# Angles, decays and masks moved to other places and engines, conv tiles loaded ahead of own rows, own keys and values in one pass

**Profiler page.** How to read it: one execution, slowest core, us unless ns; L and a number is a source line. 1 busy time by engine, 2 the same in 40 slices (tenths; PEclk the granted TensorE clock), 3 DMA queues, 4 the chain that set the end, 5 groups by cost and what they waited for, 6 DMA issues and landing times.

```text
span 588.6 us, 8148 instructions; the slowest of 8 cores (586.9 to 588.6 us)
## 1 busy us (share of the span) xinstructions
PE 574.6 (98%) x3280; PEld 500.7 (85%) x3280; DVE 411.8 (70%) x604; ACT 267.4 (45%) x410; POOL 249.1 (42%) x130
## 2 busy tenths in 40 slices
PE   7999989999999999999999999999999999999995
PEld 6889868888888888889988998889988988989974
DVE  2479986999999722664964877446695695695773
ACT  4688932321111222546251965454556265274253
POOL 3795034533222434229763013310572471562553
PEclk8999999999999999999999999999999999999999
DMA  7996301222223332388276544444555555555401
GB/s 229 332 329 202 129 24 39 104 73 71 73 71 99 117 117 98 116 193 300 72 207 226 174 146 143 144 144 152 193 193 179 183 191 192 185 179 187 171 1 71
DMA packets 25572, 89.02 MB, mean 151 GB/s; under 512 B 2848, under 2 KB 4128, under 8 KB 25408
## 3 DMA queue, kind: packets, MB, share of 16 engines
q1 hardware_dynamic: 25536, 88.51, 46.3%
HBM read 87.45 MB, written 1.05 MB: 150 GB/s over the span
## 4 chain that ended last, share of the span: by engine, by line
PE 83%; DVE 7%; ACT 3%; DMA 3%; SPq 2%; issue 1%; POOL 1%; POOLq 0%; DVEq 0%; ACTq 0%
PE ps L569 18%; PE ps L474 16%; PE ps L573 9%; PE ps L481 8%; PE ps L844 5%; PE ps L843 5%; PE ps L850 5%; DVE wraw_r L1157 3%; PE ps L495 3%; PE ps L500 3%; PE ps L494 3%; DMA res<-in_x_own 3%; PE ps L590 2%; PE ps L787 2%; ACT whi L887 1%
## 5 line engine op out<-in xcount | busy, mean ns | idle before, releaser
L438 POOL TENSOR_TENSOR wraw_r<-wraw,whi 128x1024 fp32r<-128x1024 f32 x48 | 127.2, 2669 | 163.1 <-ACT whi L887 163.1
L1157 DVE SCALAR_TENSOR_TENSOR wraw_r<-wraw,table,whi 128x512 fp32r<-128x512 f32 (+1 forms) x112 | 125.9, 1183 | 20.6 <-ACT whi L887 20.4
L569 PE MATMUL ps<-whi,chunk_reg_r 128*128 128x512 f32 x448 | 125.3, 401 | 1.8 <-DVE rope_reg L1239 1.8
L569 PEld LDWEIGHTS ps<-whi,chunk_reg_r 128*128 128x128 f32 x448 | 84.2, 190 | 22.0 <-DVE rope_reg L1239 2.2
L887 ACT ACTIVATE whi<-wraw,table 128x512 fp32r<-128x512 f32 (+1 forms) x112 | 78.1, 776 | 7.7 <-DMA wraw<-in_tiles 7.5
L573 PE MATMUL ps<-wraw_r,chunk_reg_r 128*128 128x512 f32 x224 | 71.0, 398 | 0.0
L887 ACT ACTIVATE whi<-wraw 128x1024 fp32r<-128x1024 f32 x64 | 65.4, 1057 | 9.3 <-DMA wraw<-in_tiles 9.2
L392 POOL TENSOR_TENSOR rope_reg<-rope_reg 128x512 f32<-128x512 f32 x16 | 20.7, 1295 | 101.9 <-DVE rope_reg L1239 93.9
L945 ACT ACTIVATE chunk_reg_r<-chunk_reg 128x1024 fp32r<-128x1024 f32 x14 | 14.8, 1059 | 106.7 <-DMA chunk_reg<-in_xt_rest 106.7
L1286 DVE SCALAR_TENSOR_TENSOR acc_reg<-own_reg,table,acc_reg 128x256 f32<-128x256 f32 x120 | 63.2, 599 | 0.0
L844 PE MATMUL ps<-rope_reg_r,whi 128*128 128x256 f32 x256 | 62.1, 281 | 0.0
(11 more groups left out here) (257 smaller groups left out, 1086.0 us busy)
## 6 DMA issues: line engine op xcount, KB each, us to landing
wraw<-in_tiles SPq DMA_DIRECT2D x128, 512.0 KB, 3.4
chunk_reg<-in_xt_rest SPq DMA_DIRECT2D x14, 512.0 KB, 4.3
rope_reg<-in_x_rest SPq DMA_DIRECT2D x14, 512.0 KB, 5.2
own_reg<-in_xt_halo SPq DMA_DIRECT2D x8, 144.0 KB, 9.1
res<-in_x_own SPq DMA_DIRECT2D x2, 512.0 KB, 13.5
own_reg<-in_mem_t SPq DMA_DIRECT2D x1, 1024.0 KB, 9.0
rope_reg<-in_mem SPq DMA_DIRECT2D x2, 512.0 KB, 3.2
rope_reg<-in_fin_w SPq DMA_DIRECT2D x1, 512.0 KB, 6.4
```

What stands on the lines that cost most here:

```text
L438: pool.tensor_tensor(wlo[:, s, :], wraw[:, s, :], whi[:, s, :], ALU.subtract).then_inc(w_lo_pool, 1)
L569: mm(ps[:, pair + c, :], x, whi[:, s, 512 * c:512 * c + 512], start=(k == 0 and opening), stop=False)
L1157: dve.scalar_tensor_tensor(out=wlo[:, s, cut], in0=wraw[:, s, cut], scalar=cols[:, c:c + 1], in1=whi[:, s, cut], op0=ALU.mult, op1=ALU.sub ...
```

**Timings so far.**

| what | value |
|---|---|
| median of three runs | 591.36 us |
| the profiled execution: its time, and the span of its slowest core | 590.68 us, 588.6 us |
| TensorE busy | 574.6 us, 98% |
| VectorE busy | 411.8 us, 70% |
| ScalarE busy | 267.4 us, 45% |
| GpSimd busy | 249.1 us, 42% |
| DMA, mean over the span | 151 GB/s |

**Reference program.**

```python
h = rmsnorm(x, mix_norm_w); proj = h @ w_in
p_q, p_k, p_v, p_g = proj[..., :512], proj[..., 512:1024], proj[..., 1024:1536], proj[..., 1536:2048]
p_a, p_b = proj[..., 2048:2560], proj[..., 2560:]
# retention: 4 heads of 128, forward and backward, in chunks
ang = positions * 10000.0 ** (-arange(64) / 64)      # rotary angles
q, k = rotate(p_q, cos(ang), sin(ang)), rotate(p_k, cos(ang), sin(ang)) * 128 ** -0.5
lg_f, lg_b = log_sigmoid(decay_f), log_sigmoid(decay_b)
y_f = sum over m <= n of exp(lg_f * (n - m)) (q_n . k_m) v_m
y_b = sum over m >  n of exp(lg_b * (m - n)) (q_n . k_m) v_m
y_ret = silu(p_g) * (groupnorm(y_f + y_b) * gn_w + gn_b)
# convolution: 31 taps, each channel by itself
y_conv = silu(layernorm(conv(p_a * sigmoid(p_b), conv_w) + conv_b))
x = x + concat(y_ret, y_conv) @ w_out
x = x + cross_attention(rmsnorm(x), rmsnorm(mem))
x = x + relu(rmsnorm(x) @ w_ff1) ** 2 @ w_ff2
out = rmsnorm(x)
```

**Change tried.** VectorE in place of GpSimd now computes the rotary angles, between the first low parts, with a multiply and an add fused in one instruction; GpSimd makes its iotas ahead of the low parts of x. The decays (log_sigmoid, with Exp and Ln on ScalarE) stand at the very start. The masks' and chunk weights' exponents, which stood between the query and the key rotations, stand among the conv and key tiles' low parts. The first piece of x is loaded ahead of the table, two conv tiles ahead of the own rows, and their splits move with them. The own keys and values of both blocks are made in one pass over the tiles, and the queries' transposes follow it. The warm-up has 20 matmuls in place of 12.

```diff
@@ -298,14 +298,18 @@
+            load_xth(0)
             sp.dma_start(table[:, :], d["table"]).then_inc(cols_in, 16)
-            for k in range(KT):
+            load_tile(QG)
+            for k in range(1, KT):
                 load_xth(k)
                 load_tile(QG + k)
+            load_tile(AB)
+            load_tile(AB + 1)
             for t in range(TT):
...
             sp.dma_start(edge_rows, d["x_edge"]).then_inc(edge_in, 16)
-            for i in range(AB, KV + 2):
+            for i in range(AB + 2, KV + 2):
                 load_tile(i)
@@ -356,9 +360,6 @@
-            for k in range(KT):
-                pool.wait_ge(xth_h, k + 1)
-                pool.tensor_tensor(xth_lo[:, k, :], xth_raw[:, k, :], xth_hi[:, k, :], ALU.subtract).then_inc(xth_l, 1)
             pool.iota(diff, pattern=[[-P, 2], [1, T]], base=0, channel_multiplier=-1,
@@ -367,21 +368,9 @@
-            n_pos = RC + TT
-            def step(ins, n):
-                ins.then_inc(tab, 1)
-                pool.wait_ge(tab, n)
-            pool.wait_ge(pos_ok, 1)
-            step(pool.tensor_tensor(ang, pos_f[:, :].unsqueeze(2).to_broadcast([P, n_pos, HALF]),
-                                    freq[:, :].unsqueeze(1).to_broadcast([P, n_pos, HALF]), ALU.mult), 1)
-            step(pool.tensor_scalar(turns, ang, float(1 / (2 * np.pi)), MAGIC, ALU.mult, ALU.add), 2)
-            step(pool.tensor_scalar(turns, turns, -MAGIC, None, ALU.add), 3)
-            for m, part in enumerate(TWO_PI_PARTS):
-                step(pool.tensor_scalar(cos_t, turns, -part, None, ALU.mult), 4 + 2 * m)
-                step(pool.tensor_tensor(ang, ang, cos_t, ALU.add), 5 + 2 * m)
-            step(pool.tensor_scalar(ang, ang, 3.1415925, -3.1415925, ALU.min, ALU.max), 10)
+            for k in range(KT):
+                pool.wait_ge(xth_h, k + 1)
+                pool.tensor_tensor(xth_lo[:, k, :], xth_raw[:, k, :], xth_hi[:, k, :], ALU.subtract).then_inc(xth_l, 1)
@@ -514,7 +503,7 @@
             pe.wait_ge(consts, 4)
-            for _ in range(12):
+            for _ in range(20):
                 pe.matmul(ps[:, 0, 0:P], ones[:, :], ones[:, :], start=True, stop=True)
@@ -545,30 +534,50 @@
-            def keys_values(j):
-                pair = 2 * (j % 2)
-                if j < 2:
-                    pe.wait_ge(ab_b, 2)
-                    pe.wait_ge(ab_a, 2)
-                else:
-                    pe.wait_ge(rope_t, 3 * j + 3)
-                    pe.wait_ge(v_ev, j - 1)
-                    pe.wait_ge(xc_l, j - 1)
+            def own_keys_values():
+                pe.wait_ge(ab_b, 2)
+                pe.wait_ge(ab_a, 2)
                 for k in range(KT):
...
                     s = i % SLOTS
-                    if j < 2:
-                        high, low = own_hi(k, j), own_lo(k, j)
+                    def high_parts(j):
+                        for x, opening in ((own_hi(k, j), True), (own_lo(k, j), False)):
+                            for c in range(2):
+                                mm(ps[:, 2 * j + c, :], x, whi[:, s, 512 * c:512 * c + 512], start=(k == 0 and opening), stop=False)
+                    def low_part(j):
+                        for c in range(2):
+                            ins = mm(ps[:, 2 * j + c, :], own_hi(k, j), wlo[:, s, 512 * c:512 * c + 512], start=False, stop=(k == KT - 1))
+                        return ins
+                    pe.wait_ge(w_hi, HI_COUNT[i + 1])
+                    if k < KT - 1:
+                        high_parts(0)
+                        high_parts(1)
+                        lo_ready(i)
+                        low_part(0)
+                        low_part(1)
                     else:
-                        high, low = xc_hi[j % 2][:, k, :], xc_lo[j % 2][:, k, :]
-                    if j == 0:
-                        pe.wait_ge(w_hi, HI_COUNT[i + 1])
+                        lo_ready(i)
+                        for j in range(TT):
+                            high_parts(j)
+                            low_part(j).then_inc(kv_mm, 1)
+            def keys_values(j):
+                pair = 2 * (j % 2)
+                pe.wait_ge(rope_t, 3 * j + 3)
+                pe.wait_ge(v_ev, j - 1)
+                pe.wait_ge(xc_l, j - 1)
+                for k in range(KT):
+                    s = (KV + k) % SLOTS
+                    high, low = xc_hi[j % 2][:, k, :], xc_lo[j % 2][:, k, :]
                     for x, opening in ((high, True), (low, False)):
...
                             mm(ps[:, pair + c, :], x, whi[:, s, 512 * c:512 * c + 512], start=(k == 0 and opening), stop=False)
-                    if j == 0:
-                        lo_ready(i)
                     for c in range(2):
@@ -590,10 +599,10 @@
-            def turn_queries_keys():
+            def turn_queries_keys(*ns):
                 pe.wait_ge(ab_a, 4)
                 pe.wait_ge(ab_b, 4)
-                for n in range(4):
+                for n in ns:
                     pe.wait_ge(rope_out, 2 if n < 2 else 4)
@@ -618,12 +627,12 @@
-            keys_values(0)
-            keys_values(1)
+            own_keys_values()
+            turn_queries_keys(0, 1)
             for r in range(RC):
...
                 if r == 0:
-                    turn_queries_keys()
+                    turn_queries_keys(2, 3)
                 if r:
@@ -889,7 +898,8 @@
             act.activation(ss[:, 27:28], eps, ACT.Square).then_inc(tab_first, 1)
-            act.wait_ge(cols_in, 16)
+            act.wait_ge(lg_dve, 1)
+            act.activation(lg[:, 1], lg[:, 0], ACT.Exp, scale=-1.0).then_inc(lg_act, 1)
@@ -901,22 +911,22 @@
                 act.activation(xth_hi[:, k, :], xth_raw[:, k, :], ACT.Copy).then_inc(xth_h, 1)
+                if k == 0:
+                    act.wait_ge(lg_dve, 2)
+                    act.activation(lg[:, 3], lg[:, 2], ACT.Ln).then_inc(lg_act, 1)
+                    act.wait_ge(cols_in, 16)
                 split_high(QG + k)
+            split_high(AB, AB + 1)
             act.wait_ge(x_own_in, 16 * TT)
...
             row_squares(edge_rows, 26, own_sq, TT)
+            split_high(AB + 2)
             act.wait_ge(consts, 6)
...
             act.activation(r_edge[:, :], ss[0:2 * HALO, 26:27], ACT.Sqrt, bias=eps[0:2 * HALO, :], scale=1.0 / D).then_inc(own_sd, 1)
-            split_high(8, 9)
-            act.wait_ge(lg_dve, 1)
-            act.activation(lg[:, 1], lg[:, 0], ACT.Exp, scale=-1.0).then_inc(lg_act, 1)
-            split_high(10)
-            act.wait_ge(lg_dve, 2)
-            act.activation(lg[:, 3], lg[:, 2], ACT.Ln).then_inc(lg_act, 1)
             split_high(11)
@@ -933,9 +943,9 @@
             conv_gates(0)
-            split_high(16, 17, 18, 19, 20, 21)
+            split_high(16, 17, 18, 19, 20, 21, 22)
             conv_gates(1)
-            split_high(22, 23)
+            split_high(23)
             act.wait_ge(tab_abs, 1)
@@ -1167,35 +1177,69 @@
-            split_low(*range(8))
+            def decays(first, end):
+                for n in range(first, end):
+                    if n == 1:
+                        dve.wait_ge(lg_act, 1)
+                    if n == 6:
+                        dve.wait_ge(lg_act, 2)
+                    if n == 0:
+                        ins = dve.scalar_tensor_tensor(out=lg[:, 0], in0=dec[:, :], scalar=-1.0, in1=dec[:, :], op0=ALU.mult, op1=ALU.max)
+                    elif n == 1:
+                        ins = dve.tensor_scalar(lg[:, 2], lg[:, 1], 1.0, None, ALU.add)
...
+                    else:
+                        ins = dve.tensor_tensor(lg[:, 5], lg[:, 5], lg[:, 4], ALU.subtract)
+                    step(lg_dve, ins, n + 1)
+            n_pos = RC + TT
             dve.wait_ge(cols_in, 16)
-            dve.tensor_copy(pos_f[:, :], pos_i[:, :]).then_inc(pos_ok, 1)
+            decays(0, 1)
+            step(tab, dve.tensor_copy(pos_f[:, :], pos_i[:, :]), 1)
+            step(tab, dve.tensor_tensor(ang, pos_f[:, :].unsqueeze(2).to_broadcast([P, n_pos, HALF]),
+                                        freq[:, :].unsqueeze(1).to_broadcast([P, n_pos, HALF]), ALU.mult), 2)
+            decays(1, 2)
+            step(tab, dve.tensor_scalar(turns, ang, float(1 / (2 * np.pi)), MAGIC, ALU.mult, ALU.add), 3)
+            step(tab, dve.tensor_scalar(turns, turns, -MAGIC, None, ALU.add), 4)
+            decays(2, 9)
+            for m, part in enumerate(TWO_PI_PARTS):
+                if m:
+                    split_low(m - 1)
+                step(tab, dve.scalar_tensor_tensor(out=ang, in0=turns, scalar=-part, in1=ang, op0=ALU.mult, op1=ALU.add), 5 + m)
+            split_low(2)
+            step(tab, dve.tensor_scalar(ang, ang, 3.1415925, -3.1415925, ALU.min, ALU.max), 8)
+            split_low(3)
+            dve.scalar_tensor_tensor(out=turns, in0=ang, scalar=-1.0, in1=ang, op0=ALU.mult, op1=ALU.max).then_inc(tab_abs, 1)
+            split_low(*range(4, 11))
             dve.wait_ge(own_sd, 2)
...
```

(49 more changed lines are left out.)

**Effect.** The kernel now needs 0.56% less time.

The kernel after takes 588.34 us (the median of 587.67, 587.76, 588.91 and 658.24) where the kernel before takes 591.50 us in the same comparison; the ratio is 0.9944 (95% interval 0.9930 to 0.9958). That is 3.2 us faster, about two thirds of the 4.9 us that the prediction summed up. In some executions, here the one of 658.24 us, a die or the whole chip was granted a lower TensorE clock (0.81 to 0.95 where the others have 0.99): they are left out of the ratios, and where an experiment met nothing else (points 1 to 4 and 7), only the order and the waits in its trace are used, not the time.

The account below looks back on a forecast made before the run. TensorE, busy for 98% of the span, was taken to bound the kernel. The terms 0.96 + 1.82 + 1.6 + 1.0 - 0.5 gave about 4.9 us, so 586.5 us, range 584.2 to 589.2.

Parts of the forecast that it names:

- The step that the masks' move removes this wait: Between query and key rotations: masks of 3.71 and 2.73 us leave VectorE's path, so TensorE's 1.82 us wait should go.
- let the query transposes cover the rotation: After the own keys and values: TensorE's query transposes run during VectorE's key rotation, helping remove the 1.82 us wait.
- The step that the angles fit: VectorE at the start: about eight operations at about 1.2 us, three before the first tile, the rest between low parts.
- 0.5 us for new waits: Allowance subtracted from the summed gain for new waits, given with the angle operations added on VectorE.
- 1 us of gain at the start: First real matmuls: eight more warm-up matmuls shrink the 3.17 us gap and save 1 of 1.5 us of slow matmuls.
- the conv tile's wait: TensorE before the first conv tile: conv tiles land ahead of the own rows, so the 0.96 us wait should go.
- The slow matmuls behind the rotation wait: TensorE behind the 1.82 us wait for the first rotated keys: about 1.6 us of slow matmuls go with it.
- a forecast of -3.4: Behind the start: the 1.82 us rotation wait and about 1.6 us of slow matmuls behind it go.
- one that had the wrong sign: The start: gains of 0.96 us (conv tile wait) and 1.0 us (warm-up), less 0.5 us of new waits.

Follow-up runs that it names:

- points 1 to 4 and 7: Kernel after with 1: angles behind low parts (622.6 us); 2: masks back; 3: two passes; 4: own-keys stage undone (2 to 4: 622.7 to 623.0); 7: 4 plus absolute values back.

**Why the prediction was right in direction and too large.**

**The main cause of the gain.** VectorE has less to do between the last conv tile and the first key rotation, so TensorE no longer waits 1.82 us for the first rotated keys and values, nor runs slowly behind that wait. The change removes this wait twice over. With the masks, the two passes and the transposes put back, the wait stayed away (a gap of 0.1 us is left; 587.05 to 587.45 us at the full clock, the kernel before 591.21 to 592.32): the rest of the change is enough. 1.14 us of the wait is one operation, the absolute values of the angles (128x1024), that now stands at the start. Shown by putting it back as well: TensorE then waited 1.10 or 1.11 us on all four cores that were granted the full clock; what the time would rise by was not shown. The other 0.66 us is read from the traces and was not isolated: VectorE began the gating of the second conv half 0.86 us behind the start of the own keys before, without idle time in front, and 0.20 us behind it in that experiment, after 3.17 us of idle time.

**The step that the masks' move removes this wait: enough, but not needed.** The prediction took the masks off VectorE's path between the rotations and let the query transposes cover the rotation. Masks and exponents took 8.7 us there, more than the wait. With them in their new place and the own keys in two passes, VectorE had the first keys and values out 6.9 and 8.2 us before TensorE had ended these passes, read on two cores at granted clocks of 0.91 and 0.90, where the passes were 1.2 and 2.4 us longer. By estimate that leaves some 4 us even with those passes at the full clock and the other 1.8 us of VectorE's work put back. But the wait stays away without this move, so the gain can't be put down to it; and what it would do by itself on the kernel before, where it loads the conv tiles' stage, was not run. In the whole change VectorE now idles 7.2 us ahead of the key rotation, which nothing uses.

**The step that the angles fit: wrong, and the largest miss.** The prediction let three angle operations fit ahead of the first tile and the rest between low parts, with 0.5 us for new waits, and counted 1 us of gain at the start and 0.96 us for the conv tile's wait. In place of -1.5 us the first conv tile started 2.70 us later on the slowest core (34.32 before, 37.02 after). Four angle operations stand ahead of the first low part, and with them the decays, to which the prediction gave no price. The table lands at 4.05 to 5.90 us, the decays and angles run for 6.5 to 7.2 us, on the slowest core 3.0 us of it the decays, and TensorE stood for up to 3.16 us waiting, with eight matmuls of 3.38 us behind it where 2.03 is the pace. Without the decays the four angle operations would nearly fit, by an estimate from these rows: from the table to the first matmul, when the first high part is done, there are 3.65 to 5.70 us, and the angles take 4.2. No run separates the two. That their place is the cause is shown by order alone: with the first low part ahead of the angles and most of the decays, its matmuls followed without a wait, and the one execution at the full clock took 586.77 us (the whole change 587.67 to 588.91). The rest does not fit either: an angle step and a low part took up to 3.55 us together where TensorE takes a tile in 2.80, so waits of 0.4 to 1.0 us in all stayed on seven of eight cores. Even so the start gave next to nothing: the median core's first conv tile came at 33.7 us there and at 33.9 before, and the first matmuls came no earlier (8.2 to 10.3 us, before 8.2 to 9.4).

**What held.** The wait for the first conv tile went, 0.96 us on the slowest core and up to 2.8 us on others: the tiles are there when the queries' and gates' matmuls end. The slow matmuls behind the rotation wait went too, 1.47 us in place of the 1.6 that were counted, though only three of eight cores had them. The first eight matmuls took 2.13 us on the slowest core, not 3.52, with 1.45 us of idle time ahead of them in place of 3.17; that the longer warm-up did this was not isolated, and the wait for the low part ate it. Not counted were 0.75 us in the conv tiles, where a wait of 0.38 us for a low part and the restart behind it went. So -4.2 us behind the start, against a forecast of -3.4, and +2.7 in the start, against -1.5. That the time still came within 2 us of the forecast is partly luck: a term that was left out made up for part of one that had the wrong sign.

**What was not thought of: the slowest core.** Before, the wait for the first conv tile drew the cores together: the matmuls of their first low parts began at 10.2 to 13.0 us, their first conv tiles at 33.1 to 34.3, and the two cores that were first at the one waited longest at the other (2.57 and 2.82 us). With that wait and the rotation wait gone, a core's start goes straight to its end: 33.93 to 37.02 us at the first conv tile, 83.95 to 87.05 at the first other block, and spans of 584.1 to 587.1. The core whose table landed last (5.90 us, the others by 4.57) is the slowest one. How late it lands is partly chance: in the two other executions at the full clock the slowest core's span was 585.9 us, 1.2 us less, so that its first conv tile, by this estimate, came about 1.5 us later than before and not 2.7. The median core of a die went from 587.1 and 587.4 us to 584.7, about 2.5 us, the slowest of the same two executions only from 588.6 to 587.1. Whether the table's place behind the first piece of x made it late was not tried.

**What to carry to other kernels.**

Idle time ahead of the first work is only free up to the first thing that the bottleneck engine wants: put that first and the filling behind it, and compare filling plus regular work with the bottleneck's pace for one tile (here 3.55 against 2.80 us). Price the small operations too: nine of them took 3.0 us here. When a change makes several moves against one wait, undo them one at a time and then together: here two groups of moves were each enough, and undoing the larger one cost nothing, as one operation of 1.14 us and 0.66 us of lateness made up the wait. A wait for something that lands late draws the early cores back to the late ones and so hides the scatter of their starts; once it goes, the slowest start sets the time.

**What the runs showed of the hardware.**

VectorE and GpSimd hold each other up, and the one that begins second pays. The four mask operations of 128x512 (128 partitions, 512 elements each) took 3.71 us in their old place and 1.67 us in the new one. GpSimd of the kernel before on core 2, and of the kernel after on core 5:

```profile
76.94 2.59 POOL L388 TENSOR_TENSOR chunk_reg_r<-chunk_reg,chunk_reg_r 128x1024 fp32r<-128x1024 f32 x1
```

```profile
75.05 1.30 POOL L381 TENSOR_TENSOR own_reg<-rope_reg 128x512 f32<-128x512 f32 x1 [50.69 <-DVE rope_reg L1291]
```

In the old place GpSimd worked from 76.94 to 79.53 us and the masks ran from 77.30 to 81.01, so they ended 1.5 us behind it; in the new one GpSimd had been idle for 50.69 us. Likewise with GpSimd's low parts of x at the start, on core 5 after the change: the two fused angle steps that began before GpSimd's operation (11.82 and 18.19 us) took 1.23 and 1.21 us, and GpSimd's operation beside them 1.63 and 1.72, where it took 0.81 when it began first. The two that began while GpSimd was at work (14.71 and 23.61 us) took 1.82 and 1.83 us, and weight low parts 1.70 to 1.72 where they take 1.28 or 1.29 otherwise. So the price of an operation on VectorE hangs on what GpSimd has begun at that moment.

The Trainium skill, "SBUF — State Buffer", section "Who interferes with whom", says that tensor_scalar can enter a mode that takes the pair of ports shared with GpSimd, and that the later of the two then waits for the whole instruction of the other. The trace agrees: the masks ended 1.5 us after GpSimd's operation did, close to the 1.67 us that the four took with GpSimd idle.
